# Attention blocks of a hybrid encoder layer: the value product between the two dense groups

## The diff under test

In attention blocks with two dense groups TensorE now runs the first group, then the value product, then the second group. The orders of the other engines follow: ScalarE evicts the first group, then the attention output, then the second group; VectorE adds the output's halves (`add_out`) ahead of evicting the second group. In the last head the value product stands between the two branch products; VectorE's two `gate_product` stand on either side of `add_out`, and ScalarE's two `gate_tanh` stay ahead of the output. Nothing is computed that was not computed before, and no buffer, wait or transfer is added.

```diff
--- before.py
+++ after.py
@@ -1291,13 +1291,16 @@
                             load_rows(i, h, 1)
                     if not dense and j == 0:
                         ym_hi(2, 3, 4)
-                    for g in M_BESIDE[j]:
+                    for g in M_BESIDE[j][:1]:
                         if dense and g < 12:
                             evac_m(g, h, 1)
                     if not dense and j >= 1:
                         gate_tanh(2 * j - 2)
                         gate_tanh(2 * j - 1)
                     evac_o(j, h)
+                    for g in M_BESIDE[j][1:]:
+                        if dense and g < 12:
+                            evac_m(g, h, 1)
                     if not dense and j == 0:
                         ym_hi(5)
                 store_o(NB - 1, h)
@@ -1617,12 +1620,13 @@
                                             ).then_inc(b_mlod, 1)
                     if j + 1 < NB:
                         normalise(j + 1, h)
+                    if not dense and j >= 1:
+                        gate_product(2 * j - 2)
+                    add_out(j, h)
                     for blk in vo[1:]:
                         evac_vo(blk, h, 1)
                     if not dense and j >= 1:
-                        gate_product(2 * j - 2)
                         gate_product(2 * j - 1)
-                    add_out(j, h)
                 if not dense:
                     for n in range(2 * NB - 2, 3 * KT):
                         gate_product(n)
@@ -2091,12 +2095,15 @@
                 for j in range(NB):
                     a_turn(j, h)
                     if is_dense:
-                        for g in M_BESIDE[j]:
+                        m_dense(M_BESIDE[j][0], h, 1)
+                    elif j >= 1:
+                        branch_m(2 * j - 2)
+                    a_values(j, h)
+                    if is_dense:
+                        for g in M_BESIDE[j][1:]:
                             m_dense(g, h, 1)
                     elif j >= 1:
-                        branch_m(2 * j - 2)
                         branch_m(2 * j - 1)
-                    a_values(j, h)
                 if not is_dense:
                     for n in range(2 * NB - 2, 3 * KT):
                         branch_m(n)
```

## What the kernel has to compute

```python
z = rmsnorm(x, pre_mix_norm) @ w_in + b_in
aq, ak, av, mq, mk, mv, mo, mi, mf, gates = split(z)
# windowed attention, 16 query heads of 64 in 4 groups, blocks of 128 queries over at most 3 key blocks
def block_fn(j, qj, kj, vj):
    s = einsum('bqgrd,bkgd->bgrqk', qj, kj) * scale + alibi
    s = where(valid, s, -inf)
    p = softmax(concatenate([s, sink_col]), axis=-1)[..., :-1]
    return einsum('bgrqk,bkgd->bqgrd', p, vj)
ym = bidirectional_mlstm(mq, mk, mv, mo, mi, mf, mlstm_norm)      # 4 heads of 256
merged = sigmoid(g_att) * (ya @ w_att_branch) + sigmoid(g_mlstm) * (ym @ w_mlstm_branch)
x = x + rmsnorm(merged @ w_out, post_mix_norm)
x = x + rmsnorm((gelu(conv(a)) * gate) @ w_ffn_down, post_ffn_norm)   # a, gate = split(rmsnorm(x) @ w_ffn_up)
```

## Where the time went without the edit

| | |
|---|---|
| median of 3 runs | 2625.26 us (2623.15 to 2626.13) |
| profiled execution | 2627.28 us, span 2625.5 us |
| mean granted TensorE clock | 0.978 of full speed |
| TensorE matmul (PE) busy | 2515.5 us, 96% |
| VectorE (DVE) busy | 1248.8 us, 48% |
| ScalarE (ACT) busy | 673.2 us, 26% |
| GpSimd (POOL) busy | 1472.3 us, 56% |
| chain that ended last | PE 85%, DVE 8%, ACT 2% |

### Its profile

One profiled execution on the slowest core, in us unless ns is written; L12 is line 12 of the kernel. 1 busy time (PEld: TensorE's weight loads), 2 busy tenths in 40 slices (PEclk: granted clock), 3 DMA queues, 4 the chain that ended last, 5 costly groups with the idle time before them and its releaser, 6 DMA issues.

```text
span 2625.5 us, 39076 instructions
## 1 busy us (share of the span) xinstructions
PE 2515.5 (96%) x14636; PEld 2306.9 (88%) x14636; DVE 1248.8 (48%) x2141; ACT 673.2 (26%) x1519; POOL 1472.3 (56%) x1980
## 2 busy tenths in 40 slices
PE   8999999999999999995998999999999999999996
PEld 6778888888888888884787999999999999999996
DVE  3614557264654557264764536677541225533102
ACT  4202443234432443235332123222110111111001
POOL 3225620464115620445333467898888879988883
PEclk9999999999999999997998999999999999999998
DMA  3122211231122211223424443323323342322321
GB/s 126 39 92 87 65 39 31 94 95 47 35 83 87 65 39 30 96 79 115 153 85 148 128 131 105 113 69 108 112 80 126 105 164 72 112 72 80 116 85 56
DMA packets 117778, 233.79 MB, mean 89 GB/s; under 512 B 10360, under 2 KB 63192, under 8 KB 117640
## 3 DMA queue, kind: packets, MB, share of 16 engines
q1 hardware_dynamic: 77704, 202.95, 23.8%
q10 hardware_dynamic: 39936, 28.98, 4.0%
HBM read 184.35 MB, written 47.46 MB: 88 GB/s over the span
## 4 chain that ended last, share of the span: by engine, by line
PE 85%; DVE 8%; ACT 2%; DVEq 2%; DMA 1%; POOL 1%; issue 1%; SPq 0%; POOLq 0%; ACTq 0%
PE ps L1831 21%; PE ps L1832 21%; PE ps L1833 21%; PE ps L1866 2%; PE ps L2027 2%; PE ps L1868 2%; PE ps L1867 2%; PE ps L1941 2%; PE ps L1956 2%; PE ps L2046 2%; PE ps L1933 1%; PE ps L1842 1%; ACT prob L1212 1%; DVE acc L1674 1%; DVE prob L1541 1%
## 5 line engine op out<-in xcount | busy, mean ns | idle before, releaser
L703 POOL TENSOR_TENSOR ring_h<-raw,colt 128x256 fp32r<-128x256 f32 x672 | 470.5, 730 | 339.8 <-PE ps L1833 339.1
L707 POOL TENSOR_TENSOR ring_l<-raw,ring_h 128x256 fp32r<-128x256 f32 x672 | 547.1, 844 | 23.9
L1831 PE MATMUL ps<-h_h,ring_h 128*128 128x320 f32 (+1 forms) x1408 | 438.4, 311 | 3.3 <-DVEq L1750 3.3
L1833 PE MATMUL ps<-h_h,ring_l 128*128 128x320 f32 (+1 forms) x1408 | 437.4, 311 | 0.0
L1832 PE MATMUL ps<-h_l,ring_h 128*128 128x320 f32 (+1 forms) x1408 | 437.4, 311 | 0.0
L1831 PE MATMUL ps<-ht_h,unit_h 128*128 128x512 f32 (+1 forms) x1080 | 395.1, 366 | 3.0 <-DVE ht_l L1350 2.6
L1833 PE MATMUL ps<-ht_h,unit_l 128*128 128x512 f32 (+1 forms) x1080 | 384.0, 356 | 0.0
L1832 PE MATMUL ps<-ht_l,unit_h 128*128 128x512 f32 (+1 forms) x1080 | 384.0, 356 | 0.0
L1831 PEld LDWEIGHTS ps<-h_h,ring_h 128*128 128x128 f32 x1408 | 266.2, 189 | 4.0 <-DVEq L1750 3.6
L1833 PEld LDWEIGHTS ps<-h_h,ring_l 128*128 128x128 f32 x1408 | 266.5, 189 | 0.0
L1832 PEld LDWEIGHTS ps<-h_l,ring_h 128*128 128x128 f32 x1408 | 266.0, 189 | 0.4 <-issue 0.2
(11 more groups left out here) (246 smaller groups left out, 5058.1 us busy)
## 6 DMA issues: line engine op xcount, KB each, us to landing
raw<-w SPq DMA_DIRECT2D x168, 512.0 KB, 3.6
unit_raw<-w SPq DMA_DIRECT2D x61, 512.0 KB, 4.4
bw<-exponent_rows_scratch ACTq DMA_DIRECT2D x40, 256.0 KB, 3.7
gate_scratch<-g_st SPq DMA_DIRECT2D x32, 256.0 KB, 3.4
xr<-xt SPq DMA_DIRECT2D x2, 2568.0 KB, 10.4
x_scratch<-x SPq DMA_DIRECT2D x2, 2568.0 KB, 11.2
zo_scratch<-o_st SPq DMA_DIRECT2D x40, 128.0 KB, 1.7
ym_scratch<-y_st ACTq DMA_DIRECT2D x40, 128.0 KB, 2.0
```

The source lines that it names most:

```text
L703: nc.gpsimd.tensor_tensor(ring_h[:, k:k + 2, slot * P:(slot + 1) * P], raw[:, rslot, k:k + 2], one_col.unsqueeze(2).to_broadcast([P, 2, P] ...
L707: last = nc.gpsimd.tensor_tensor(ring_l[:, k:k + 2, slot * P:(slot + 1) * P], raw[:, rslot, k:k + 2], ring_h[:, k:k + 2, slot * P:(slot + ...
L1831: mm(out_ap, wh, hi(k + k_first), start=first and k == 0, stop=False)
L1833: ins = mm(out_ap, wl, hi(k + k_first), start=False, stop=last and k == kts - 1)
```

## Forecast, written ahead of the run

TensorE was taken to bound the kernel, so new waits add to the end: 36 us in three dense heads, 11 us in the last, 1 to 3 us for semaphores and clock, about 49 us; forecast 2674 us, range 2659 to 2692 us.

## Measured

Slower: a run takes 2.0% more time than it did.

| | before | after |
|---|---|---|
| median | 2624.38 us (2623.15 to 2626.13) | 2678.79 us (2677.14 to 2680.44) |
| span of the profiled execution | 2625.5 us | 2678.6 us |
| PE busy | 2515.5 us | 2529.3 us |
| mean granted TensorE clock | 0.978 | 0.974 |

The change makes the kernel 54 us slower, ratio 1.0203 with a 95% interval of 1.019 to 1.0215. The forecast was 2674 us in a range of 2659 to 2692 us.

What follows compares the result with a forecast made beforehand.

Steps and rivals of the forecast that it cites:

- each wait at full price: Attention stage: TensorE bounds the kernel and does the same work afterwards, so every new wait adds to the end.
- blocks 5 to 7 of a dense head: Dense heads: blocks 4 to 7 lose about 1.6 us each, the values being due at 707.29 and prob_l done at 708.99.
- The dense heads: Three heads with dense groups: 12 us lost a head, 36 us in three.
- Block 4: Dense heads: counted among blocks 4 to 7, with a loss of about 1.6 us each.
- Block 1: Dense heads: first group of only 256 columns, values due at 649.90 and prob_l ending at 653.59, 3.7 us lost.
- The lower clock: Whole kernel: 1 to 3 us for semaphores and for matmuls at the lower clock after the longer waits.
- The last head: Last head's branch pairs: two lose about 4 us each, three others 0.3 to 1.7 us, together 11 us.
- blocks 4 and 7, whose first group is narrow: Last head: the two branch pairs that begin with 256 columns lose about 4 us each.
- Blocks 3 and 6: Last head: three branch pairs beyond the two beginning with 256 columns lose 0.3 to 1.7 us.
- a way to the other side: Last head: earlier add_out and output eviction shorten the chain, prob_l comes earlier, waits close: 2618 us; chance of faster 0.03.
- a narrow second group loses little: Last head: where the second group is narrow, a present wait for the next block's normalisation takes the loss up.

## Afterwards

### Why the prediction was right

**The main cause.** The prediction said that the value product would stand between the groups waiting for its last operand prob_l, the low part of the transposed probabilities, which VectorE finishes only some 7 us after the transposes, while one dense group covers 5.5 us of it, or less with 256 columns. That is the main cause of the 54 us, where 49 us had been forecast. TensorE waits 53.3 us for prob_l in 32 places after the change and 5.0 us in one place before. When VectorE made prob_l ahead of the next block's row maxima, all 32 waits were gone, and the changed order of TensorE then took 2648.1 us against 2653.6 us for the old order with the same swap, where without that swap the changed order is 54 us slower. Those two kernels are themselves 22 and 27 us slower than the kernel before, as their transposes wait for the probabilities instead. With the eviction orders of ScalarE and VectorE put back and only TensorE's order changed, the loss stayed whole, 2684.8 us against 2626.2 us.

**No slack behind it.** The prediction took each wait at full price, as TensorE bounds this stretch. In blocks 5 to 7 of a dense head 1.55 us were lost a block (15.2 to 16.8 us from one block's transposes to the next), where 1.6 us had been forecast. The waits read 1.25 us there. The other 0.3 us are overlap lost at the stop: a matmul of 512 columns is listed with 0.39 us and followed after 0.23 us, and the first one behind a wait is followed after 0.34 us. With the change in the three dense heads alone, the kernel took 2671.3 us, and its trace was 40.0 us late at the start of the last head's attention and 38.5 us behind it: little was given back. The prediction said of the stage from 620 to 780 us, which it calls the third head's and which is the second's, that nearly all of its 3.6 us of waits lay ahead of block 0; the trace has 2.3 us there, 1.1 us ahead of block 9 and 0.2 us ahead of block 3. The sum does not use this.

**The dense heads were a little under-sized.** The forecast was 12 us a head, 36 us in three; the traces show 12.3, 16.3 and 13.4 us, 42 us, half clock included. Two terms were too small.
- Block 4 was put at 1.6 us like its neighbours and lost 2.7 us in one head and 4.2 and 4.3 us in two. Its wait for prob_l in the second head is 2.33 us and not 1.25 us, since three small operations of VectorE take 0.36, 0.62 and 0.60 us there and not 0.16, 0.17 and 0.16 us as in block 6; the kernel before had them at 0.48, 0.17 and 0.16 us in this block. GpSimd makes the low part of a weight unit at that time:

```profile
707.48 2.33 POOL L717 TENSOR_TENSOR unit_h<-unit_raw,colt 128x256 fp32r<-128x256 f32 x4 [15.94 <-DMA unit_raw<-w]
709.96 2.81 POOL L721 TENSOR_TENSOR unit_l<-unit_raw,unit_h 128x256 fp32r<-128x256 f32 x4
```

- Block 1 was put at 3.7 us and lost 2.8 us in the first head, 4.4 and 4.7 us in the others. The same meeting was in block 1 of the second head before, from which the prediction had read (small operations of 0.74, 0.63 and 0.61 us at 650 us), and the 3.7 us that were read there included it. After the change GpSimd's burst and VectorE's chain met less there (0.30, 0.50 and 0.16 us), and the wait is 2.57 us. The forecast took a duration from one meeting as if it belonged to the block. Where more than 3.7 us were lost, half clock followed the wait.

**The lower clock was under-sized.** It was put at 1 to 3 us together with semaphores. The granted clock fell from 0.978 to 0.974: TensorE was busy at half clock for 70.5 us before and for 86.1 us after. An estimate of the cost is half of the 15.6 us between them, some 8 us, and it lies within the losses of the heads. The matmuls' busy time grew by 13.8 us; the rest of that fits the overlap lost at some 30 stops. Behind the waits of 2.3 to 2.8 us in blocks 1 and 4 of the second and third head, matmuls of 512 columns followed at 0.43 us and not at 0.23 us for a while, 714.6 to 718.2 us for one: half speed, 1.2 GHz. In the first head the waits of these two blocks, 2.58 and 2.40 us, were followed at full speed, and so was every wait of 1.6 us and less. Nothing run here tells why the clock fell behind four of these six waits and not behind the other two. The Trainium skill, "TensorE: Matmul & The Clock Gate", section "HAM oscillation — how this bites in real kernels", describes a kernel in which TensorE loses its clock in a gap that comes back again and again, and pays for the return to full clock each time and not once. The trace agrees in blocks 4 and 7 of the last head: each has a wait of 3.84 us with half speed behind it, and each loses 6.5 us.

**The last head came out right by two errors.** The forecast was 11 us, and 11.0 us is what the trace shows; that they agree is luck. Up to its block 9 it lost 15.5 us: blocks 4 and 7, whose first group is narrow, lost 6.5 us each and not 4 us, as half clock follows a wait of 3.84 us. Block 2 lost 2.5 us where nothing was forecast. Blocks 3 and 6 lost 0.2 and 0.0 us, where the forecast had up to 1.7 us for such a block, since they held a spell of half clock before (16.9 and 16.8 us long, where such blocks take 15.2 us) and hold none after the change. The prediction counted two pairs of groups that begin with 256 columns; there is a third in block 1, which takes 24 us with other waits in it and lost nothing. Then 4.5 us came back, which the prediction's sum did not hold. It had named an earlier add_out in the last head only as a way to the other side, and that is where they come from: the store of block 9 leaves one group earlier, the gates that are queued behind it arrive in time, and TensorE no longer waits 2.6 us for a gate product and runs at half clock behind it. With the eviction orders of ScalarE and VectorE put back and TensorE's order kept changed, the 4.5 us were gone again in the trace, and TensorE waited 2.84 us there.

What held of this head is that a narrow second group loses little: blocks 5 and 8 lost 0.0 and 0.4 us, since the new wait takes the place of one ahead of the next transposes (block 5), or shrinks to 0.19 us (block 8). Block 2 is of the same kind and lost its 2.5 us.

### What to carry to other kernels

When a product is moved ahead of work that used to cover it, look up when its last operand is ready, counted from the event that starts the chain, and compare that with the work that is left in between: 7 us against 5.5 us was 1.5 us in each block of the plain kind, more where the work in between was narrow. If the order is wanted, move the operand's maker first, and count what that delays: here 53 us of waits for prob_l went and 29 us more of waits for the probabilities came (20.2 to 48.8 us), and the kernel stayed 22 us slower than the one before. Allow for half clock as well: here it followed four of six waits of 2.3 to 2.8 us and none of 1.6 us and less.

### What the runs showed of the hardware that was not expected

Small operations of VectorE (128 partitions x 4 elements) between 330 and 1110 us took 0.16 us on average and at most 0.17 us when GpSimd was not making a weight unit, and 0.46 us on average and up to 0.63 us in the 21 cases that met it (after the change; before it 0.16 us on average in the one kind, and 0.50 us and up to 0.74 us in the 12 cases of the other). These bursts of GpSimd last 5 us and begin when a weight load lands, so a change of tempo on TensorE moves which block meets one. The Trainium skill, "SBUF — State Buffer", section "Who interferes with whom", has VectorE and GpSimd arbitrate for a shared pair of ports, where an operation with two inputs in SBUF contends with a GpSimd operation that reads SBUF. The trace agrees as far as one such operation, the sum of the sink and the bias at 712.18 us, took 0.60 us and not 0.16 us while GpSimd subtracted. The operation ahead of it, with one input, took 0.62 us and not 0.17 us. Large operations did not all suffer: the row maxima took 2.19 and 1.75 us in block 4 beside the burst as in block 6 without it, while the low part of the query, with two inputs in SBUF, took 1.30 us and not 0.85 us in block 1 of the second head. No run here took GpSimd's burst away, so the cause is read from the overlap and not shown by an experiment.
